# A two-layer trunk on 8 cores: the input read transposed and split before its norm, the root applied to the products, and the first stage put in another order

## The chip, the cores and the metric

The kernel runs as one program on the 8 NeuronCores of one Trainium2 chip, without any exchange between cores. Its time is the device time in microseconds (us) of the slowest core. The kernel before took 452.93 us as the median of 3 runs (451.88 to 464.66). In the text TensorE is PE (its weight loads PEld), VectorE is DVE, ScalarE is ACT, GpSimd is POOL, SyncE is SP.

## The reference

One sequence of 512 tokens with 1024 features passes two layers. Cut to what matters here, with the shapes of this case:

```python
h = x                                              # 512 x 1024
for layer in range(2):
    y = rms_norm(h, gains[layer][0])               # y = h * root(h) * gain, root = 1/sqrt(mean(h^2) + 1e-6)
    if layer == 0: y = attn_ssm_mixer(y, ...)      # y @ w_in (1024 x 2848), attention + state space, @ w_out
    else:          y = chunked_gmlp(y, ...)
    h = h + rms_norm(y, gains[layer][1])
    h = h + rms_norm(swiglu_ffn(rms_norm(h, gains[layer][2]), ...), gains[layer][3])
```

In layer 0 the product with `w_in` is cut into queries (512 columns), compressed keys and values (KC, 2 x 128), selected and window keys (KS, 2 x 128), their values with gate and dt columns (VV, 288), the input of a causal convolution (XBC and C, 8 x 128) and z (Z, 512). The root of a token is one number per row of `h`, so `(h * root * gain) @ w = root * ((h * gain) @ w)`: it can be applied to the input or to each product.

## The kernel before

Each core computes 64 tokens of the output; two neighbouring cores share a chunk of 128 tokens, and each works out that chunk (the last, "own" one) with the up to 384 tokens before it, a window of 512 tokens in four tiles of 128.

**The stream of weights.** All weights lie in HBM as 219 units of 128 x 1024 fp32 (512 KB), in the order in which they are used: VV (3 units), KC (2), KS (2), Q (4), W1 (8), XBC (6), C (2), Z (4), OUT0 (8), then both feed-forward parts and the second mixer (180). SP loads them in that order (`load`, L372) into slots of a ring: 11 slots up to Z (unit u lies in slot u mod 11), 28 afterwards. A load waits until the unit that had the slot before is used up (`unit_used`), and SP waits in order.

**Split products.** To keep fp32 accuracy, a unit is split into a rounded part and the rest: ACT makes the rounded part (`hi`, L448, six slots `whi`), DVE (`lo`, L869) or POOL (`lo`, L771) subtracts it. The input is split likewise (`whole_hi`, `whole_lo`), and three products hi x hi, lo x hi, hi x lo add up in PSUM (L1327 to L1329 with 512 columns, L1338 to L1340 with 288 or 512). W1 and everything from the second half of layer 1 on is multiplied unsplit.

**The first stage, tile by tile.** Per tile of 128 tokens: ACT squares and sums (L456), DVE adds eps, POOL takes the power -0.5 (L765), DVE multiplies by root and gain (L886; the gain row is spread over the partitions by two products, L1368), PE transposes (L1346), ACT and DVE split the transposed tile (L466, L893). Then PE multiplies in the order VV, KC, KS, Q. From dt (part of VV) DVE and ACT work out the decays of the state space in many small steps on 128 x 32 tiles (`sm`, L921 to L952), with two small products between (cums, L1386, L1387). ACT copies the keys (L513) and, behind them, the queries (`prob`, L518); PE transposes the queries (L1410); ACT and DVE split them (L526, L988). DVE adds the position terms to the compressed keys (`blocks`, L963); PE multiplies them by W1 in two halves, y = 0 and y = 1 (L1402), with the transposed queries between; ACT and DVE add two parts of the result (t, L532 and L994), PE transposes it (L1519). Behind that come, interleaved, the six XBC and two C units with their convolutions on DVE (`conv`, four dependent steps, L1011 and L1014), the scores, softmax and values of 16 heads (`add_bias` L1033, `scale` L1042, `attend` L1467), and the state space.

**What sets the order.** There is no scheduler: each engine's program is written out by hand, in order, with semaphores. An engine that waits holds up all that stands behind it on that engine. The order of ACT around the queries is keys of kind 0, split of XBC 0, keys of kind 1, split of XBC 1, queries, splits of XBC 2 and 3, transposed queries.

**From the first feed-forward on** PE and the stream run side by side; the last part multiplies 64 tokens, unsplit, as units land (L1476).

Of the kernel before, what the change touches and what calls it, by code (L numbers as in the profile page):

```python
# [9 lines left out]


# [25 lines left out]
U_VV = 0  # L37
U_KC = U_VV + 3
U_KS = U_KC + 2
# [13 lines left out]
U_END = U_DN1 + FT  # L53
W_SLOTS = 6
# [5 lines left out]
WARM_START, WARM_GAIN, WARM = 5, 7, 12  # L60
# [6 lines left out]
NEXT_GAINS = ((0, 2), (1, 0), (1, 2))  # L67
COLS = 32 + 8 + 4 + 64 + KT * len(NEXT_GAINS)
# [8 lines left out]
ON_POOL = [0, 2, *range(U_XBC, U_OUT0 + 4), U_OUT0 + 5]  # L77
# [27 lines left out]
def build(nc, x, gains, stream, cols, w2, dt_bias, a_log, d_skip, ln_w, ln_b, w_s, key_pad, cmp_pad, valid, pick, b_s, out):  # L105
# [25 lines left out]
    pick_t = at("pick_t", [P, HALF])  # L131
    cols_t = at("cols_t", [P, COLS])
    conv_w, conv_b, norm_w, pe2 = cols_t[:, 0:32], cols_t[:, 32:40], cols_t[:, 40:44], cols_t[:, 44:108]
    next_gain = cols_t[:, 108:COLS].rearrange("p (m k) -> p m k", k=KT)
    dtb, alog, dsk = at("dtb", [P, HEADS]), at("alog", [P, HEADS]), at("dsk", [P, HEADS])
    bs_t = at("bs_t", [P, 4])
    valid_t, cpad = at("valid_t", [P, TT]), at("cpad", [P, 32])
# [26 lines left out]
    low_tiles = [at(f"low{i}", [P, UNIT], f32r, where=where) for i, where in enumerate(unit_at)]  # L164
    tail_at = base[0]
# [8 lines left out]
    xw = at("xw", [P, OWN, D_MODEL], where=x_at)  # L174
# [4 lines left out]
    hn2 = at("hn2", [P, 2, D_MODEL])  # L179
    conv_acc, cT = at("conv_acc", [P, 2, SEQ], where=hn_at), at("cT", [P, 2, SEQ], where=hn_at + 2 * SEQ)  # L180
    dec, Mt = at("dec", [P, HEADS, P], where=hn_at), at("Mt", [P, HEADS, P], where=hn_at + HEADS * P)
    pad0 = at("pad0", [P, SEQ], where=base[0] + 2 * SEQ)
    gain_row = at("gain_row", [1, D_MODEL], where=base[0])
    prob, probT = at("prob", [P, 3, SEQ]), at("probT", [P, 2, SEQ])
    vN = at("vN", [P, TT, 256])
    x_junk = at("x_junk", [P, D_MODEL], bf16, where=base[0])
# [38 lines left out]
    with ctx:  # L225
        ps = ctx.enter_context(nc.psum_tensor("ps", [P, 8, 512], f32))

        def sem(name):
# [14 lines left out]
        xsq_done, xn_done, x_tr, whole_hi_done, whole_lo_done = (  # L243
            sem("xsq_done"), sem("xn_done"), sem("x_tr"), sem("whole_hi_done"), sem("whole_lo_done"))
# [54 lines left out]
        CONSTS = 16 * 9  # L299
# [3 lines left out]
        B_KEYS = (7, 0)  # L303
# [5 lines left out]
        def xbc_bank(j):  # L309
            return (7, 5, 6)[j % 3]  # L310
# [29 lines left out]
        R_X, R_Y, R_ROWS, R_H, R_LN = 0, TT, (6, 8, 11, 13), (7, 9, 12), 10  # L340
# [12 lines left out]
        def _(sp):  # L353
# [39 lines left out]
            window(2)  # L393
            window(3)
            sp.dma_start(cols_t[:], cols[:, :]).then_inc(consts_loaded, 16)
            for dst, src in ((dtb, dt_bias), (alog, a_log), (dsk, d_skip)):
                sp.dma_start(dst[:], src[0:1, :].broadcast_to([P, HEADS])).then_inc(consts_loaded, 16)
            sp.dma_start(valid_t[:], valid[:, :]).then_inc(consts_loaded, 16)
            sp.dma_start(pad0[:], key_pad[0:1, :].broadcast_to([P, SEQ])).then_inc(consts_loaded, 16)
            sp.dma_start(cpad[:], cmp_pad[0:1, :].broadcast_to([P, 32])).then_inc(consts_loaded, 16)  # L400
            sp.dma_start(pick_t[:], pick[:, :]).then_inc(consts_loaded, 16)
            sp.dma_start(bs_t[:], b_s[:, :]).then_inc(consts_loaded, 16)
            for u in range(3, R_SLOTS):
                load(u)
# [3 lines left out]
            for u in range(R_SLOTS, first_turn):  # L408
                if u == first_keys + K_SLOTS + X_SLOTS + F_SLOTS:
# [30 lines left out]
        def _(act):  # L440
# [19 lines left out]
            def x_square(t):  # L460
                act.wait_ge(x_loaded[t], 16)
                square(x_junk[:], h[:] if t == OWN else xw[:, t, :], stat[:, 0, t:t + 1], xsq_done, t + 2, D_MODEL)

            def x_hi(t):
                act.wait_ge(x_tr, t + 1)
                nc.scalar.activation(whole_hi[:, :, t * P:t * P + P],  # L466
                                     ps[:, 2 * t:2 * t + 2, :].rearrange("p b (k n) -> p (b k) n", n=P),
                                     ACT.Copy).then_inc(whole_hi_done, 1)

            for i in range(2):  # L470

                act.wait_ge((x_half_loaded, x_loaded[0])[i], 16)
                square(x_junk[:, 0:512], xw[:, 0, 512 * i:512 * i + 512], stat[:, 0, 4 * i:4 * i + 1], xsq_done, i + 1, D_MODEL)
            x_square(1)
            hi(0)
            x_hi(0)
            hi(1)
            hi(2)
            x_hi(1)
            x_square(2)  # L480
            x_square(3)
            x_hi(2)
            x_hi(3)
            hi(3)


            act.wait_ge(unit_used, U_KC)
            nc.scalar.activation(gates[:], ps[:, OWN, 256:256 + N_GATE], ACT.Exp, scale=-1.0).then_inc(decay_act, 1)
            hi(4)
            act.wait_ge(decay_dve, DT_IN)  # L490
            nc.scalar.activation(sm[:, 2, :], sm[:, 1, :], ACT.Exp).then_inc(decay_act, 1)
            act.wait_ge(consts_loaded, CONSTS)
            nc.scalar.activation(sm[:, 3, 0:8], alog[:], ACT.Exp).then_inc(decay_act, 1)
            hi(5)
            act.wait_ge(decay_dve, DT_W)
            nc.scalar.activation(sm[:, 5, :], sm[:, 4, :], ACT.Ln).then_inc(decay_act, 1)
            hi(6)
            for y in range(2):
                act.wait_ge(unit_used, U_KC + y + 1)
                nc.scalar.copy(cT[:, y, :], ps[:, 5 + y, :]).then_inc(c_out, 1)  # L500
                hi(7 + y)
                if y == 0:
                    act.wait_ge(decay_dve, CUMS_READ)
                    nc.scalar.activation(sm[:, 9, 24:32], sm[:, 8, 24:32], ACT.Exp, scale=-1.0).then_inc(decay_act, 1)
                    act.wait_ge(decay_dve, SUFFIX_DONE)
                    nc.scalar.activation(sm[:, 11, 0:24], sm[:, 12, 0:24], ACT.Exp).then_inc(decay_act, 1)
            hi(9)
            hi(10)
            for kind in range(2):
                act.wait_ge(unit_used, U_KS + kind + 1)  # L510
# [1424 lines left out]
```

## Time and profile before

| | |
|---|---|
| median of 3 runs | 452.93 us |
| profiled execution | 452.73 us, slowest core 7, span 451.0 us (cores 444.8 to 451.0) |
| busy: PE, DVE, ACT, POOL | 405.0 us (90%), 247.3 (55%), 204.9 (45%), 68.6 (15%) |
| DMA | 121.25 MB, mean 269 GB/s, 219 loads of 512 KB from the stream |
| granted TensorE clock, mean of the span | 0.975 of full on core 7 |

The profile is one execution, the slowest of its cores (7) in the trace. A row of the timeline gives start, duration, engine, line, operation, output <- inputs, shape, count, and in brackets how long the engine had been idle and who released it. The two slices of the profile that matter most: PE is busy nearly throughout up to 345 us, except from 62 to 67.5 us; DMA moves 70 to 110 GB/s between 79 and 124 us and about 330 GB/s behind that.

### The profile page before, as it was taken

Reading aid. Unit: us, or ns where it says so; the run is one execution under the profiler, and the core shown is the slowest. Engines: PE = TensorE matmul, PEld = TensorE weight load, DVE = VectorE, ACT = ScalarE, POOL = GpSimd, SP = SyncE. Lnnn points to the kernel's source line nnn. Section 1 sums busy time; section 2 is a strip of 40 time slices with the busy share of each in tenths; the row PEclk is TensorE's granted clock in tenths of the full one; section 3 lists DMA queues with packets and bytes.
Section 4 is the critical chain, followed back from the end, with each engine's and each line's share of the span. In section 5 each row is a group of like instructions: output and inputs, shape, how many; then the busy total and the mean of one; then the engine's idle time right before and its main releaser. Section 6 shows DMA issues by size and latency. Waiting matters only on the chain.

```text
span 451.0 us, 5586 instructions; the slowest of 8 cores (444.8 to 451.0 us)
## 1 busy us (share of the span) xinstructions
PE 405.0 (90%) x2062; PEld 270.1 (60%) x2062; DVE 247.3 (55%) x391; ACT 204.9 (45%) x338; POOL 68.6 (15%) x66
## 2 busy tenths in 40 slices
PE   7899959999999899999999999999999877766864
PEld 4798836788887668788888787874334211111210
DVE  2647935659967959999999798773102100000001
ACT  4646345415469539888776878751103100000000
POOL 1710029324204830200000000200000000000000
PEclk9999997999999989999999999999999999997899
DMA  7796297422269986999999999999999999999991
GB/s 215 236 317 213 94 274 246 111 70 93 93 193 303 340 241 217 332 337 330 249 343 339 334 311 321 338 327 293 336 321 341 317 324 328 341 297 327 330 329 58
DMA packets 36064, 121.25 MB, mean 269 GB/s; under 512 B 5314, under 2 KB 6466, under 8 KB 35907
## 3 DMA queue, kind: packets, MB, share of 16 engines
q1 hardware_dynamic: 36036, 120.88, 83.7%
q8 instruction: 17, 0.28, 0.3%
q14 instruction: 11, 0.09, 0.1%
HBM read 120.60 MB, written 0.26 MB: 268 GB/s over the span
## 4 chain that ended last, share of the span: by engine, by line
PE 63%; issue 23%; DVE 6%; DMA 4%; ACT 1%; POOL 1%; SPq 1%; POOLq 0%; DVEq 0%; ACTq 0%
PE ps L1483 9%; PE ps L1485 9%; PE ps L1484 8%; PE ps L1476 7%; PE ps L1327 5%; PE ps L1329 4%; PE ps L1328 4%; DMA raw<-in_stream 4%; PE ps L1447 1%; PE ps L1402 1%; PE ps L1338 1%; PE ps L1340 1%; PE ps L1339 1%; PE ps L1467 1%; DVE low L869 1%
## 5 line engine op out<-in xcount | busy, mean ns | idle before, releaser
L448 ACT ACTIVATE whi<-raw 128x1024 fp32r<-128x1024 f32 x113 | 113.4, 1058 | 29.4 <-DMA raw<-in_stream 13.5
L869 DVE TENSOR_TENSOR low<-raw,whi 128x1024 fp32r<-128x1024 f32 x94 | 110.5, 1231 | 7.4 <-ACT whi L448 7.3
L1476 PE MATMUL ps<-raw,y_own 128*64 128x512 f32 x240 | 59.9, 608 | 16.3 <-DMA raw<-in_stream 15.2
L1483 PE MATMUL ps<-whi,yhi 128*128 128x512 f32 x136 | 55.2, 406 | 1.6 <-DVE ylo L1047 0.7
L771 POOL TENSOR_TENSOR low<-raw,whi 128x1024 fp32r<-128x1024 f32 x19 | 45.7, 2421 | 68.3 <-ACT whi L448 68.3
L1485 PE MATMUL ps<-whi,ylo 128*128 128x512 f32 x136 | 53.7, 395 | 0.0
L1484 PE MATMUL ps<-low,yhi 128*128 128x512 f32 x136 | 53.5, 393 | 0.0
L765 POOL TENSOR_TENSOR rst<-stat,half 128x1 f32<-128x1 f32 x13 | 9.0, 711 | 261.3 <-DVE stat L1197 128.1
L1476 PEld LDWEIGHTS ps<-raw,y_own 128*64 128x64 f32 x240 | 14.2, 135 | 55.1 <-DMA raw<-in_stream 35.9
L1327 PE MATMUL ps<-whole_hi,whi 128*128 128x512 f32 (+1 forms) x96 | 36.3, 378 | 0.0
L1329 PE MATMUL ps<-whole_hi,low 128*128 128x512 f32 (+1 forms) x96 | 35.6, 371 | 0.0
L1328 PE MATMUL ps<-whole_lo,whi 128*128 128x512 f32 (+1 forms) x96 | 35.6, 371 | 0.0
L1476 PE MATMUL ps<-raw,hid_own 128*64 128x512 f32 x88 | 26.3, 708 | 9.6 <-DMA raw<-in_stream 9.6
L1258 DVE SCALAR_TENSOR_TENSOR prod<-ps,rst,act_out 128x256 f32<-128x256 f32 x5 | 2.4, 485 | 54.9 <-ACT act_out L712 54.9
L1483 PEld LDWEIGHTS ps<-whi,yhi 128*128 128x128 f32 x136 | 25.5, 188 | 9.1 <-issue 2.0
L1194 DVE TENSOR_TENSOR rows_gained<-ps,rows_gained 128x512 f32<-128x512 f32 x2 | 1.4, 692 | 50.7 <-ACT junk L456 50.7
L1485 PEld LDWEIGHTS ps<-whi,ylo 128*128 128x128 f32 x136 | 25.7, 189 | 5.7
L1484 PEld LDWEIGHTS ps<-low,yhi 128*128 128x128 f32 x136 | 25.7, 189 | 4.9
L712 ACT ACTIVATE act_out<-ps,rst 128x256 f32<-128x256 f32 x5 | 2.4, 473 | 54.1 <-PE ps L1476 54.1
L1476 PEld LDWEIGHTS ps<-raw,hid_own 128*64 128x64 f32 x88 | 6.4, 156 | 28.2 <-issue 27.9
L456 ACT ACTIVATE junk<-ps 128x512 bf16<-128x512 f32 x6 | 3.6, 600 | 36.9 <-PE ps L1476 35.8
L1327 PEld LDWEIGHTS ps<-whole_hi,whi 128*128 128x128 f32 x96 | 18.1, 188 | 3.6 <-issue 0.6
(273 smaller groups left out, 651.8 us busy)
## 6 DMA issues: line engine op xcount, KB each, us to landing
raw<-in_stream SPq DMA_DIRECT2D x219, 512.0 KB, 18.6
xw<-in_x SPq DMA_DIRECT2D x2, 512.0 KB, 8.5
rows_gained<-in_gains SPq DMA_DIRECT2D x2, 512.0 KB, 14.6
lnw_bc<-in_ln_w SPq DMA_DIRECT2D x1, 1024.0 KB, 9.9
xw<-in_x SPq DMA_DIRECT2D x2, 256.0 KB, 4.2
h<-in_x SPq DMA_DIRECT2D x1, 512.0 KB, 11.3
ws<-in_w_s SPq DMA_DIRECT2D x1, 512.0 KB, 7.9
rows_gained<-in_gains SPq DMA_DIRECT2D x4, 128.0 KB, 16.9
```

The lines of the kernel that those rows point to most:

```text
L448: nc.scalar.activation(whi[:, PLACE[k] % W_SLOTS, :], raw_tiles[raw_slot(k)][:], ACT.Copy).then_inc(hi_done, 1)
L765: nc.gpsimd.tensor_tensor(dst, mean, half[0:mean.shape[0], :], ALU.pow).then_inc(rstd_done, 1)
L771: nc.gpsimd.tensor_tensor(low_tiles[raw_slot(k)][:], raw_tiles[raw_slot(k)][:], whi[:, PLACE[k] % W_SLOTS, :].bitcast(f32), ALU.subtract). ...
L869: V_.tensor_tensor(low_tiles[raw_slot(k)][:], raw_tiles[raw_slot(k)][:], whi[:, s, :].bitcast(f32), ALU.subtract).then_inc(lo_done, 1)
L1327: T.matmul(out_ps, w_hi, y_hi, start=(kt == 0), stop=False)
L1328: T.matmul(out_ps, w_hi, y_lo, start=False, stop=False)
L1329: last = T.matmul(out_ps, w_lo, y_hi, start=False, stop=(kt == KT - 1))
L1338: T.matmul(out_ps, whole_hi[:, kt, tok], w_hi, start=(kt == 0), stop=False)
L1476: last = T.matmul(ps[HALF * hf:HALF * hf + HALF, bank, :], operands[hf], raw_tiles[raw_slot(k)][:, 512 * hf:512 * hf + 512], start=first, ...
L1483: T.matmul(o, y[0], w_hi, start=first, stop=False)
L1484: T.matmul(o, y[0], w_lo, start=False, stop=False)
L1485: return T.matmul(o, y[1], w_hi, start=False, stop=last_k)
```

## The change

- The window comes from HBM transposed (`x_cols`, four loads of 512 KB, 256 features x 512 tokens each). ACT multiplies by the gain and rounds (`whole_high`), DVE makes the rest (`whole_low`), for each of 8 blocks of 128 features; there is no norm and no PE transpose ahead of it. The transposed window lies in ring slots 7 to 10, so the loads of units 7 to 10 (Q) wait until it was read.
- KC becomes units 0 and 1, VV units 2 to 4. PE starts with KC as pieces of the window come, then VV, KS, Q. No splits of these units are left on POOL.
- The sum of squares: ACT squares the 8 blocks, DVE adds them (7 additions of 128 x 512), PE sums over the partitions (4 products with one column), DVE and POOL take the root for all 512 tokens at once; PE spreads it over the partitions, ACT copies it to `rstd_row`.
- Each product is multiplied by the root: dt and values per token, queries and gates within operations that were there before, KC (2), KS (2) and XBC/C (8) by DVE multiplications with `rstd_row`, KS and XBC/C in place in PSUM.
- Nine constants come in one array (128 x 268) as the first load. Those that POOL makes stand behind the root in its program. The own tile of x for the residual is a load of its own, ahead of unit C 0.
- The orders of ACT, DVE and PE are rewritten.

```diff
 # SP
-            sp.dma_start(gain_row[:], gains[0, 0:1, :]).then_inc(norm_gain_loaded, 16)
-            for c, signal in ((slice(0, 512), x_half_loaded), (slice(512, D_MODEL), x_loaded[0])):
-                sp.dma_start(xw[:, 0, c], x[0:P, c]).then_inc(signal, 16)
-            window(1)
-            for u in range(3):
+            sp.dma_start(cols_t[:], cols[:, :]).then_inc(cols_loaded, 16)
+            load(U_KC)
+            for i in range(KT // 2):
+                sp.dma_start(xT[:, 2 * i:2 * i + 2, :].rearrange("p k n -> p (k n)"),
+                             x_cols[i]).then_inc(xt_loaded[i], 16)
+                if i == 0:
+                    load(U_KC + 1)
+            for u in range(U_VV, U_KS):
                 load(u)
...
+            sp.wait_ge(whole_lo_done, KT)
+            sp.wait_ge(sq_done, KT)
+            for u in range(XT_SLOT, R_SLOTS):
                 load(u)
 # ACT
+            def whole_high(kt):
...
+                act.wait_ge(xt_loaded[kt // 2], 16)
+                nc.scalar.activation(whole_hi[:, kt, :], xT[:, kt, :], ACT.Identity,
+                                     scale=next_gain[:, 3, kt:kt + 1]).then_inc(whole_hi_done, 1)
...
+            keys_hi(0)
             act.wait_ge(unit_used, U_Q + 4)
             act.wait_ge(dist_done, 2 + HEADS)
-            nc.scalar.copy(prob[:, 0, :], ps[:, 1, :]).then_inc(q_copied, 1)
-            hi(21)
-            hi(22)
+            nc.scalar.mul(prob[:, 0, :], ps[:, 1, :], rst[:, 0, OWN:OWN + 1]).then_inc(q_copied, 1)
+            hi(U_XBC)
+            hi(U_XBC + 1)
+            keys_hi(1)
+            hi(U_XBC + 2)
+            hi(U_XBC + 3)
 # DVE
+            def whole_low(kt):
+                dve.wait_ge(whole_hi_done, kt + 1)
...
+                V_.scalar_tensor_tensor(whole_lo[:, kt, :], xT[:, kt, :], next_gain[:, 3, kt:kt + 1],
+                                        whole_hi[:, kt, :].bitcast(f32), ALU.mult, ALU.subtract).then_inc(whole_lo_done, 1)
...
+            def keys_scale(kind):
+                dve.wait_ge(unit_used, U_KS + kind + 1)
+                V_.tensor_tensor(ps[:, B_KEYS[kind], :], ps[:, B_KEYS[kind], :], rstd_row[:],
+                                 ALU.mult).then_inc(keys_scaled, 1)
...
             def conv(j):
...
+                n, row = (SEQ, rstd_row[:]) if j < 6 else (P + HALO, rstd_row[:, halo])
+                step(V_.tensor_tensor(src[:, 0:n], src[:, 0:n], row, ALU.mult))
 # PE
+            for pair in range(KT // 2):
+                for y in range(2):
+                    for kt in (2 * pair, 2 * pair + 1):
+                        last = first_columns(y, kt)
...
             vv_tile(0)
-            x_transpose(2)
             vv_tile(1)
-            x_transpose(3)
             vv_tile(2)
+            pe.wait_ge(sq_added, KT - 1)
+            for t in range(TT):
+                last = T.matmul(ps[:, B_ROW, t:t + 1], sq_sum[:, t * P:t * P + P], ones[:, 0:1], start=True, stop=True)
+            last.then_inc(sq_summed, 1)
             vv_tile(3)
```

How the order moves at the places of the prediction. ACT around the keys (khi), the queries (prob) and the first splits of XBC (raw_87, 88, 89, 79 are slots 8, 9, 10, 0), before:

```order
L513 CAST khi<-ps 64x512 x4
L448 ACTIVATE whi<-raw_87 128x1024
L513 CAST khi<-ps 64x512 x4
L448 ACTIVATE whi<-raw_88 128x1024
L518 COPY prob<-ps 128x512
L448 ACTIVATE whi<-raw_89 128x1024
L448 ACTIVATE whi<-raw_79 128x1024
L526 ACTIVATE q_even<-ps 64x128
```

and of the change, from the second exponential of the decays (L498) on (slots 8, 9, 10, 0 are raw_80, 81, 82, 72 here):

```order
L498 ACTIVATE sm<-sm 128x24
L504 CAST khi<-ps 64x512 x4
L510 ACTIVATE prob<-ps,rst 128x512
L446 ACTIVATE whi<-raw_80 128x1024
L446 ACTIVATE whi<-raw_81 128x1024
L504 CAST khi<-ps 64x512 x4
L446 ACTIVATE whi<-raw_82 128x1024
L446 ACTIVATE whi<-raw_72 128x1024
L521 ACTIVATE q_even<-ps 64x128
```

The queries stand ahead of all splits of XBC and of the second keys now; the transposed queries (q_even) stand behind four splits and the second keys.

DVE from the decays' last step ahead of cums (two small products of PE, whose result the steps `sm<-sm,ps` read) to the second half of the keys' position terms (blk), before (low_113 to low_115 are splits):

```order
L944 TENSOR_TENSOR sm<-sm 128x32
L869 TENSOR_TENSOR low_113<-raw_85,whi 128x1024
L948 TENSOR_SCALAR sm<-ps 128x32
L950 TENSOR_TENSOR sm<-sm,ps 128x24
L951 TENSOR_TENSOR sm<-sm,ps 128x16
L952 TENSOR_TENSOR sm<-sm,ps 128x8
L869 TENSOR_TENSOR low_114<-raw_86,whi 128x1024
L963 TENSOR_TENSOR blk<-cT,cols_t 64x8x31 x8
L869 TENSOR_TENSOR low_115<-raw_87,whi 128x1024
```

and of the change (low_108 to low_110 are the splits of Q 1 to 3):

```order
L962 TENSOR_TENSOR sm<-sm 128x32
L864 TENSOR_TENSOR low_108<-raw_80,whi 128x1024
L908 TENSOR_TENSOR blk<-cT,cols_t 64x8x31 x8
L914 TENSOR_TENSOR ps<-ps,rstd_row 128x512
L864 TENSOR_TENSOR low_109<-raw_81,whi 128x1024
L864 TENSOR_TENSOR low_110<-raw_82,whi 128x1024
L970 TENSOR_SCALAR sm<-ps 128x32
L972 TENSOR_TENSOR sm<-sm,ps 128x24
L973 TENSOR_TENSOR sm<-sm,ps 128x16
L974 TENSOR_TENSOR sm<-sm,ps 128x8
L908 TENSOR_TENSOR blk<-cT,cols_t 64x8x31 x8
```

The four small steps on cums stood ahead of all position terms; now the first eight of these, a scaling of keys and the splits of Q 1 to 3 stand ahead of them. At a convolution the scaling by the root (L1003) is a new instruction in front of the first step (L1008), which waits for it.

## Rows read from the trace of the kernel before

**Rows 1.** Busy time by stretch, core 7: PE, PEld, DVE, ACT, POOL, PEclk, DMA, GB/s.

```profile
120.00:130.00 10.00, 10.00 (x74) 8.71 (x74) 9.61 (x25) 6.35 (x13) 0.00 (x0) 1.00 0.40 121
275.00:345.00 70.00, 69.24 (x364) 39.67 (x362) 29.74 (x48) 27.49 (x52) 4.60 (x5) 1.00 1.00 326
345.00:451.00 106.00, 74.40 (x280) 18.11 (x280) 6.41 (x15) 6.56 (x18) 1.09 (x2) 0.94 0.91 296
```

**Rows 2.** Timeline, ACT: two landings, first keys, split of XBC 0, transposed queries.

```profile
8.14 1.06 ACT L456 ACTIVATE x_junk<-xw 128x1024 bf16<-128x1024 f32 x1 [0.79 <-DMA xw<-in_x]
13.76 1.06 ACT L448 ACTIVATE whi<-raw 128x1024 fp32r<-128x1024 f32 x1 [0.16 <-DMA raw<-in_stream]
47.59 2.40 ACT L513 CAST khi<-ps 64x512 fp32r<-64x512 f32 x4 [1.17 <-PE ps L1329]
62.32 1.06 ACT L448 ACTIVATE whi<-raw 128x1024 fp32r<-128x1024 f32 x1 [12.33 <-DMA raw<-in_stream]
69.28 0.26 ACT L526 ACTIVATE q_even<-ps 64x128 fp32r<-64x128 f32 x1
```

**Rows 3.** Chain that ended last: query transposes, second W1 half (start, us).

```profile
67.53 1.12 PE ps L1410 x4
68.65 6.13 PE ps L1402 x32
```

**Rows 4.** Timeline, PE: VV tiles 2 and 3, KC, cums, first W1 half, transposes.

```profile
24.09 0.38 PE L1338 MATMUL ps<-whi,whole_hi 128*128 128x288 f32 x1
30.54 0.40 PE L1327 MATMUL ps<-whole_hi,whi 128*128 128x512 f32 x1
41.46 0.31 PE L1386 MATMUL ps<-sm,upper 128*128 128x32 f32 x2
58.37 3.67 PE L1402 MATMUL ps<-raw,blk 128*62 128x256 f32 x32
80.37 0.45 PE L1519 MATMUL ps<-ident,t 62*128 62x62 f32 x4
124.47 0.60 PE L1467 MATMUL ps<-ident,prob 128*128 128x128 f32 x4
```

**Rows 5.** Busy time of PE by stretch, then PEclk, DMA share, GB/s.

```profile
72.00:74.00 2.00, 2.00 (x14) 0.57 0.66 238
156.00:158.00 2.00, 0.46 (x4) 1.00 1.00 344
158.00:160.00 2.00, 1.85 (x7) 0.77 0.99 336
```

**Rows 6.** Timeline, DVE: small steps, split, position terms, the sum t, scale.

```profile
37.88 0.19 DVE L944 TENSOR_TENSOR sm<-sm 128x32 f32<-128x32 f32 x1
42.76 1.22 DVE L869 TENSOR_TENSOR low<-raw,whi 128x1024 fp32r<-128x1024 f32 x1
43.89 4.43 DVE L963 TENSOR_TENSOR blk<-cT,cols_t 64x248 f32<-64x248 f32 x8
74.20 2.10 DVE L992 TENSOR_TENSOR sm<-sm 128x24 f32<-128x24 f32 x1
76.33 0.68 DVE L994 TENSOR_TENSOR t<-ps,t 62x512 f32<-62x512 f32 x1
117.35 1.95 DVE L1042 TENSOR_SCALAR prob<-prob,gates,att 128x512 f32<-128x512 f32 x1
123.69 0.55 DVE L1042 TENSOR_SCALAR prob<-prob,gates,att 128x512 f32<-128x512 f32 x1
```

**Rows 7.** Timeline, POOL: a constant, five splits, one split.

```profile
22.79 1.27 POOL L803 TENSOR_TENSOR d<-d,pad 128x512 f32<-128x512 f32 x1
66.95 11.66 POOL L771 TENSOR_TENSOR low<-raw,whi 128x1024 fp32r<-128x1024 f32 x5 [1.15 <-ACT whi L448]
116.64 2.38 POOL L771 TENSOR_TENSOR low<-raw,whi 128x1024 fp32r<-128x1024 f32 x1 [3.97 <-ACT whi L448]
```

**Rows 8.** Page, section 6: the loads (KB each, median us to landing).

```profile
raw<-in_stream SPq DMA_DIRECT2D x219, 512.0 KB, 18.6
```

More of the change, by code:

```diff
@@ L102, in slot_before, with build @@
     return earlier[-1] if earlier else None
-def build(nc, x, gains, stream, cols, w2, dt_bias, a_log, d_skip, ln_w, ln_b, w_s, key_pad, cmp_pad, valid, pick, b_s, out):
+def build(nc, x, x_cols, gains, stream, cols, w2, ln_w, ln_b, w_s, key_pad, out):
     from contextlib import ExitStack
@@ L470, in _ @@
[L470 to L487, printed above, removed]
@@ new lines, in _ @@
+            hi(U_KC)
+            whole_high(0)
+            whole_high(1)
+            hi(U_KC + 1)
+            for kt in range(2, KT):
+                whole_high(kt)
+            for k in range(U_VV, U_KS):
+                hi(k)
+            for kt in range(KT):
+                x_square(kt)
+            hi(U_KS)
+            hi(U_KS + 1)
+            act.wait_ge(unit_used, U_KS)
+            act.wait_ge(own_scales, 1)
+            nc.scalar.activation(gates[:], ps[:, OWN, 256:256 + N_GATE], ACT.Exp,
+                                 scale=rst[:, 0, 4:5]).then_inc(decay_act, 1)
@@ L498, in _ @@
[L498 to L510, printed above, removed]
+            for r in range(1, 4):
+                hi(U_Q + r)
+            act.wait_ge(decay_dve, CUMS_READ)
+            nc.scalar.activation(sm[:, 9, 24:32], sm[:, 8, 24:32], ACT.Exp, scale=-1.0).then_inc(decay_act, 1)
+            act.wait_ge(decay_dve, SUFFIX_DONE)
+            nc.scalar.activation(sm[:, 11, 0:24], sm[:, 12, 0:24], ACT.Exp).then_inc(decay_act, 1)
@@ L511, in _, with keys_hi @@
+            def keys_hi(kind):
+                act.wait_ge(keys_scaled, kind + 1)
                 for g in range(GROUPS):
@@ L593, in _ @@
                     act.wait_ge(unit_used, U_Z + 4)
-                    nc.scalar.activation(zN[:], ps[:, B_Z, :], ACT.Tanh, scale=0.5).then_inc(z_tanh, 1)
+                    nc.scalar.activation(zN[:], ps[:, B_Z, :], ACT.Tanh, scale=rst[:, 0, 5:6]).then_inc(z_tanh, 1)
                     act.wait_ge(ssm_seg, 1)
@@ L922, in _ @@
-            step(V_.tensor_scalar(sm[:, 1, :], sm[:, 0, :], -1.0, None, ALU.mult))
-            V_.tensor_tensor(sm[:, 1, :], sm[:, 1, :], sm[:, 0, :], ALU.min).then_inc(decay_dve, 1)
-            lo(4)
-            V_.tensor_scalar(cols_t[:, 0:40], cols_t[:, 0:40], 0.5, None, ALU.mult).then_inc(conv_halved, 1)
-            for t in range(TT):
-                V_.tensor_copy(vN[:, t, :], ps[:, t, 0:256]).then_inc(v_out, 1)
-            step(V_.tensor_scalar(gates[:], gates[:], 1.0, None, ALU.add))
@@ new lines, in add_squares @@
+            def add_squares(kt):
+                dve.wait_ge(sq_done, kt + 1)
+                if kt > 1:
+                    dve.wait_ge(sq_added, kt - 1)
+                V_.tensor_tensor(sq_sum[:], sq[:, 0, :] if kt == 1 else sq_sum[:], sq[:, kt, :],
+                                 ALU.add).then_inc(sq_added, 1)
+            lo(U_KC)
+            whole_low(0)
+            whole_low(1)
+            lo(U_KC + 1)
+            for kt in range(2, KT):
+                whole_low(kt)
+            for k in range(U_VV, U_KS):
+                lo(k)
@@ new lines, in _ @@
+            for kt in range(1, KT):
+                add_squares(kt)
+            lo(U_KS)
+            dve.wait_ge(sq_summed, 1)
+            V_.tensor_scalar(stat[:, 0, 0:TT], ps[:, B_ROW, 0:TT], 1.0 / D_MODEL, RMS_EPS, ALU.mult,
+                             ALU.add).then_inc(mean_ready, 1)
+            lo(U_KS + 1)
+            dve.wait_ge(rstd_done, R_X + 1)
+            V_.tensor_scalar(rst[:, 0, 4:5], rst[:, 0, OWN:OWN + 1], -1.0, None, ALU.mult)
+            V_.tensor_scalar(rst[:, 0, 5:6], rst[:, 0, OWN:OWN + 1], 0.5, None, ALU.mult).then_inc(own_scales, 1)
@@ new lines, in _ @@
+            dve.wait_ge(row_out, 1)
+            for y in range(2):
+                dve.wait_ge(unit_used, U_KC + y + 1)
+                step(V_.tensor_tensor(cT[:, y, :], ps[:, 5 + y, :], rstd_row[:], ALU.mult))
+            step(V_.tensor_scalar(gates[:], gates[:], 1.0, None, ALU.add))
+            V_.reciprocal(gates[:], gates[:])
+            dve.wait_ge(decay_act, SP_EXP)
+            V_.tensor_scalar(sm[:, 4, :], sm[:, 2, :], 1.0, None, ALU.add).then_inc(decay_dve, 1)
+            dve.wait_ge(decay_dve, DT_W)
```

292 lines of the change are left out of this document (123 added, 169 removed).

## The prediction

> **What bounds the kernel now.** I read the windows first. From 345 to 451 us the loads move 296 GB/s at a share of 0.91 while PE works 74 of 106 us, and from 275 on their share is 1.00: the last part goes at the pace of the stream. But between 120 and 130 us the share is 0.40 while PE is busy throughout [rows 1]: there the loads wait for slots, that is, for PE. So the stream doesn't set when the tail starts; what PE gains or loses up to the end of the attention moves everything behind it by as much. I then followed the chain of waits to where PE last stood still. It names the transposes of the queries at 67.53 [rows 3]. The first half of W1 is over at 58.37 + 3.67 = 62.04 [rows 4]; PE then idles 5.5 us. The timeline of ACT shows why: it stood 12.33 us idle until 62.32 for the landing of XBC 0, whose split is ahead of the copy of the queries [rows 2]. The idle has a second price: the second half of W1 takes 6.13 us [rows 3], where the same 32 products took 3.67. The granted clock is still 0.57 on average in 72 to 74 [rows 5], so it stood at its lower level (1.2 GHz) from 67.53 to about 73.7, which is 3.1 us of lost work. The transposes of t, the mark I compare by, stand at 80.37 [rows 4].
>
> **The start.** Landings are read from ACT: 1.06 MB at 8.14, 2.62 MB at 13.76 [rows 2], 0.28 MB per us or 1.87 us a unit. In the new order the constants and KC 0 (0.66 MB) are there at about 7, the first quarter of x at 8.6, all of x and KC (3.3 MB) at 16. Two steps of ACT at 0.6 for half a row, with the rest on DVE 0.7, put the first product at 10.1. I assume the lower clock for as long as after the idle at 67.53, 6.2 us, so until 16.3: 12 products of 512 columns at 0.455, waiting once for the split of KC 1, to 15.6, then 36 at 0.2275 (48 took 10.92 from 30.54 to 41.46 [rows 4]): KC is done at 24.1, bound by PE, not by landings. VV's 96 products at 0.134 (48 took 6.45 from 24.09 to 30.54 [rows 4]) and the 4 sums and 2 spreads of the root, 0.4, end at 37.4. Before, VV and KC ended at 41.46. The removed norm, PE transposes and POOL splits lay in that time; the squares (8 on ACT) and 7 additions on DVE are costed at nothing, since VV's 13 us cover about 8 us of them; without that cover they would hold the root, needed only at 37.4.
>
> **The decays, now ahead of the keys.** From 37.7 DVE has 8 steps of the decays ahead of cums at 0.19 [rows 6], 1.5; the halved columns and three steps on gates and exponentials, 0.8; four values, 1.4 (half the 0.68 of 512 columns from PSUM each [rows 6]); two KC scalings, 1.5; 5 more small steps, 1.0 with waits; splits of Q 0 to 3 at 1.13 from start to start (42.76 to 43.89), 4.6; eight position terms, 4.46 (start 43.89, 4.43 long); a scaling of keys, 0.7; four steps on cums, 0.75: 16.9 with small gaps. That gives 54.6. A stop by POOL comes on top. DVE's step at 74.20 took 2.10 us where the same kind took 0.19 at 37.88 [rows 6], and POOL was in a run of five splits of 2.33 each, with a boundary at 66.95 + 4 x 2.33 = 76.3, where it let go [rows 7]. POOL's constants (1.27 for one at 22.79 [rows 7]) are moved behind the root, to about 35 to 40, beside these steps. Between nothing and one whole constant, 0 to 1.3, I take 1.1, near the upper end, since several dependent steps are exposed: DVE is done at 55.7. The Trainium skill ("SBUF — State Buffer", section "Who interferes with whom") says that a VectorE instruction with two SBUF inputs and a GpSimd one that reads SBUF exclude each other, the second waiting until the first is done, which speaks against this move. The pair of rows at 74.20 agrees; if every one of the constants held DVE for its length, the time would be about 450.8.
>
> **From KS to the transposed t.** PE: KS 48 products, from 37.4 with gaps to 49.2. Q (24 products, 5.5) waits for the last two splits and ends at 56.3, the first half of W1 at 60.3 (3.67 and a gap). ACT: exponentials of cums 0.3, keys 0 2.40 [rows 2], then the copy of the queries: 58.9, so the queries no longer wait for the stream and PE's transposes follow W1 at 60.3 without idling; the 5.5 us and the low clock go. What is late next stands on ACT: from 58.9 two splits of XBC (1.06 [rows 2]) to 60.9, keys 1 to 63.3, two splits to 65.3, eight q of 0.26 [rows 2] to 67.7, two splits to 69.7, its part of t to 70.2. These splits of XBC are there in time if they land as they did: the loads of XBC 0 to 2 are released early, XBC 3 takes slot 0, freed when the first W1 unit is used at about 57.5. DVE finishes q at 70.2 and has the small step of 74.20 before its part of t: 0.2 to 2.1 as POOL's run of splits stands, I take 1.3; then 0.68 [rows 6] and the transposes of t at 72.4: 80.37 - 72.4 = **8.0 earlier**. PE has come to the place at 70.1 (60.3 + 1.12 for the query transposes, 3.67, and 5 for what stood between 74.78, the end of W1's second half, and 80.37 [rows 3, 4]), so it idles 2.3 us. In the same trace, PE was busy 0.46 of 156 to 158, and the clock was 0.77 in 158 to 160 [rows 5], with about 3 us at the lower level; I charge **1.5** (bounds 0 and 3.1, the loss behind the 5.5 us idle; the 2 us idle is nearer).
>
> **The convolutions.** Eight scalings of PSUM by the root are added on DVE: 6 of 0.7 (0.68 for 512 columns [rows 6]) and 2 of 0.25, 4.7 us. The first two run while DVE waits for PE. The others lie in the attention, where DVE is busy 9.61 of 10 us and PE all 10 [rows 1]: 3.4 us with little slack. But POOL's split at 116.64 takes 2.38, to 119.02, and a scale of DVE beside it takes 1.95 instead of 0.55 [rows 6, 7]: whatever DVE is late up to 119.02 is in part absorbed by a hold that ends then in any case. From 0 to 3.4, I take **0.9** of idle at attend's transposes (124.47 [rows 4]), nearer the lower end for that hold.
>
> **The sum.** -8.0 + 1.5 + 0.9 = -5.6, against the profiled execution's 452.73 (span 451.0 and 1.7 around it): **447.1 us**. The median of the runs, 452.93, lies 0.2 above that execution, which I neglect. The tail from 345 on should keep its 106 us.
>
> **Rivals.** (1) *The small stops don't come*: POOL holds neither cums nor the step ahead of t, and PE's wait before t is too short to lower the clock. The transposes of t come at 70.0: -10.4 + 0.9 gives 443.2. For it: neither stop has been seen at its new place. Against: the same step was held in the trace, by the same splits. (2) *DVE becomes the bound of the attention*: nothing absorbs the scalings, 3.4 instead of 0.9, and PE's pauses lower the clock once more, 1.5: 451.1, no change. For it: 9.61 of 10. Against: the hold up to 119.02. (3) *The change moves the start but not the end*: if the stream could not deliver earlier, the tail would take back the gain, about 452. Against: the share of 0.40 at 120 to 130, and that slots are given back earlier when PE is. (4) *Slower, a wait on the stream in the place of the old one*: the queries' transposed splits now stand behind the split of XBC 3 on ACT. A load takes a median of 18.6 us from issue to landing [rows 8]. Released at 57.5, XBC 3 lands at 76, ACT's q come 10.7 us later than 65.3, the transposes of t at 83.1, 2.7 later than before; with the idle of PE costing 3.1 by the clock and 0.9 behind, 452.73 + 2.7 + 3.1 + 0.9 = 459.4. It costs from a landing 7.8 us after the release on, and makes the kernel slower than before past about 12 us. Against: the median is that of a full queue; here few loads are under way, and at the start units landed every 1.87 us [rows 2].
>
> **How the numbers follow.** The forecast has 0.45, about 444 to 449.5 by its bounds; rival 1 0.25, 441.5 to 444.5; rival 2 0.13; rival 3 0.10; rival 4 0.07. The range 442.0 to 452.0 takes in the forecast, rivals 1 and 2 and half of rival 3, and leaves out rival 4 and the ends. 2%, about what can be told from no change here, is 9.1 us: 443.9 and 462.0. Faster by more: 0.20 of rival 1 and 0.05 of the forecast, 0.25. Slower by more: less than half of rival 4, 0.03. Within: 0.72.
>
> **What would show it.** First product near 10, VV done near 37, last step on cums near 55.7 with a stop of DVE beside POOL's constants; query transposes right behind W1's first half near 60 with the clock at its upper level; transposes of t near 72 behind a short idle of PE; the split of XBC 3 on ACT without idle ahead of it; a pause of PE of about 1 us at attend's transposes; 106 us behind the first unit of the tail. A wait of ACT on a landing ahead of q, or PE behind `conv` for more than 3 us in the attention, would make the forecast wrong; so would a tail that grows by what the front gains.

## The result, and the profile after

The changed kernel took 449.83 us as the median of 17 runs (447.79 to 464.99). Against the kernel before in the same rounds the ratio is **0.9925, 95% interval 0.9901 to 0.995**: 0.75% faster, some 3.4 us, where the sum had -5.6. (In some executions the cores of one die or both run at a lower granted clock, whatever the kernel, and take longer, as in the 464.99 here; every ratio, and every time of the experiments, leaves those out.) The profiled execution took 448.45 us, 4.3 less than that of before, with core 5 the slowest (446.7; cores 439.6 to 446.7).

Busy time by stretch, core 5, with the columns of [rows 1]:

```profile
120.00:130.00 10.00, 9.61 (x62) 7.73 (x61) 8.63 (x25) 4.95 (x11) 0.00 (x0) 1.00 0.45 128
275.00:345.00 70.00, 68.78 (x350) 37.89 (x352) 27.97 (x45) 25.18 (x45) 4.05 (x4) 1.00 1.00 324
345.00:446.70 101.70, 70.20 (x268) 15.52 (x264) 5.24 (x11) 5.73 (x15) 1.10 (x2) 0.97 0.90 296
```

As in [rows 1]: the loads have slack at 120 to 130 and the end goes at the pace of the stream, 296 GB/s in both. The gain stands in front of that. PE of core 5 (first product, W1's halves with the query transposes between, transposes of t, one scores product, one product of XBC 1):

```profile
12.69 0.77 PE L1353 MATMUL ps<-whole_hi,whi 128*128 128x512 f32 x1 [8.02 <-DVE whole_lo L871]
58.85 3.67 PE L1406 MATMUL ps<-raw,blk 128*62 128x256 f32 x32
62.46 0.66 PE L1414 MATMUL ps<-ident,prob 128*128 128x128 f32 x4
63.05 3.67 PE L1406 MATMUL ps<-raw,blk 128*62 128x256 f32 x32
75.75 0.59 PE L1523 MATMUL ps<-ident,t 62*128 62x62 f32 x4 [3.35 <-DVE t L991]
76.87 0.63 PE L1438 MATMUL ps<-klo,q_even 128*128 128x512 f32 x1
79.39 0.40 PE L1324 MATMUL ps<-whole_hi,whi 128*128 128x512 f32 x1
```

The query transposes follow W1's first half without idle, and the second half takes 3.67 instead of the 6.13 of [rows 3]. But PE now stands 3.35 us ahead of the transposes of t, and behind that a product of 512 columns takes 0.63 instead of 0.40 until 79.4: the idle before W1's second half has become an idle behind it. The clock of the same core (PE busy, then PEclk, DMA share, GB/s) is at its lower level from 76 on:

```profile
76.00:78.00 2.00, 2.00 (x8) 0.50 0.94 322
78.00:80.00 2.00, 2.00 (x7) 0.67 0.94 377
```

ACT of core 5, from the copy of the queries to t:

```profile
60.27 0.69 ACT L510 ACTIVATE prob<-ps,rst 128x512 f32<-128x512 f32 x1
60.86 1.05 ACT L446 ACTIVATE whi<-raw 128x1024 fp32r<-128x1024 f32 x1
63.37 1.06 ACT L446 ACTIVATE whi<-raw 128x1024 fp32r<-128x1024 f32 x1 [1.47 <-DMA raw<-in_stream]
64.33 2.38 ACT L504 CAST khi<-ps 64x512 fp32r<-64x512 f32 x4
66.74 2.01 ACT L446 ACTIVATE whi<-raw 128x1024 fp32r<-128x1024 f32 x2
68.77 0.27 ACT L521 ACTIVATE q_even<-ps 64x128 fp32r<-64x128 f32 x1
73.06 0.57 ACT L527 COPY t<-ps 62x512 f32<-62x512 f32 x1
```

The query transposes are done at 63.1, yet ACT comes to q only at 68.77, behind three splits of XBC, one of them 1.47 us late by its landing, and the second keys.

One core is not enough here, since the cores differ by up to 4 us in the changed kernel. So I took the same marks in every core's timeline; a row of this table is the mean of eight starts (us) in the profiled execution:

| kernel | W1's first half | query transposes | transposes of t (idle of PE ahead) | first attend | fifth attend | last group of `root_diag` products |
|---|---|---|---|---|---|---|
| before | 58.7 | 67.9 | 79.8 (0) | 95.96 | 123.84 | 342.8 |
| changed | 56.6 | 60.2 | 73.4 (3.2) | 91.74 | 120.18 | 338.9 |

The last mark lies at the start of the last part, where the stream alone counts. It moved by 3.8, about the measured gain. From it to the last instruction of an engine it takes 102 us in these two executions and 98 to 100 in all later ones, on other chips; the marks ahead of it hardly moved with the chip (338.9 here and 338.7 in run 5 for the same kernel).

### The profile page after: what moved, and what is told of

It reads as the page before. It is cut to its first block, busy times and chain, and to the rows that moved or that the text cites. A ratio compares the mean times of both kernels' runs of the same rounds, so it can differ in the third digit from the quotient of the medians.

```text
span 446.7 us, 5557 instructions; the slowest of 8 cores (439.6 to 446.7 us)
## 1 busy us (share of the span) xinstructions
PE 394.9 (88%) x2042; PEld 264.0 (59%) x2042; DVE 255.4 (57%) x412; ACT 205.4 (46%) x339; POOL 63.6 (14%) x61
## 4 chain that ended last, share of the span: by engine, by line
PE 54%; issue 24%; DVE 15%; DMA 3%; ACT 2%; SPq 0%; POOLq 0%; POOL 0%; DVEq 0%; ACTq 0%
PE ps L1487 9%; PE ps L1489 8%; PE ps L1488 8%; PE ps L1480 7%; DVE low L864 2%; DMA xT<-in_x_cols 2%; DVE conv_acc L1011 2%; PE ps L1335 2%; PE ps L1337 1%; PE ps L1336 1%; PE ps L1451 1%; DMA raw<-in_stream 1%; PE ps L1353 1%; PE ps L1354 1%; PE ps L1355 1%
## 5 line engine op out<-in xcount | busy, mean ns | idle before, releaser
L864 DVE TENSOR_TENSOR low<-raw,whi 128x1024 fp32r<-128x1024 f32 x96 | 112.9, 1231 | 17.0 <-ACT whi L446 16.8
L769 POOL TENSOR_TENSOR low<-raw,whi 128x1024 fp32r<-128x1024 f32 x17 | 41.0, 2425 | 43.9 <-ACT whi L446 43.9
L760 POOL TENSOR_TENSOR rst<-stat,half 128x1 f32<-128x1 f32 x9 | 6.8, 782 | 250.7 <-DVE stat L1194 127.5
L1480 PE MATMUL ps<-raw,hid_own 128*64 128x512 f32 x88 | 25.2, 649 | 10.2 <-DMA raw<-in_stream 10.1
L1324 PE MATMUL ps<-whole_hi,whi 128*128 128x512 f32 (+1 forms) x80 | 30.3, 378 | 0.0
L1325 PE MATMUL ps<-whole_lo,whi 128*128 128x512 f32 (+1 forms) x80 | 29.6, 370 | 0.0
L1326 PE MATMUL ps<-whole_hi,low 128*128 128x512 f32 (+1 forms) x80 | 29.6, 369 | 0.0
L1480 PEld LDWEIGHTS ps<-raw,hid_own 128*64 128x64 f32 x88 | 5.2, 141 | 29.5 <-issue 29.5
L454 ACT ACTIVATE junk<-ps 128x512 bf16<-128x512 f32 x6 | 3.6, 600 | 38.2 <-PE ps L1480 37.1
L1487 PE MATMUL ps<-whi,hidhi 128*128 128x512 f32 x44 | 17.3, 394 | 0.0
## 6 DMA issues: line engine op xcount, KB each, us to landing
xT<-in_x_cols SPq DMA_DIRECT2D x4, 512.0 KB, 11.1
lnw_bc<-in_ln_w SPq DMA_DIRECT2D x1, 1024.0 KB, 11.1
```

The costliest lines, as they stand in the source:

```text
L769: nc.gpsimd.tensor_tensor(low_tiles[raw_slot(k)][:], raw_tiles[raw_slot(k)][:], whi[:, PLACE[k] % W_SLOTS, :].bitcast(f32), ALU.subtract). ...
L864: V_.tensor_tensor(low_tiles[raw_slot(k)][:], raw_tiles[raw_slot(k)][:], whi[:, s, :].bitcast(f32), ALU.subtract).then_inc(lo_done, 1)
L1324: T.matmul(out_ps, w_hi, y_hi, start=(kt == 0), stop=False)
L1325: T.matmul(out_ps, w_hi, y_lo, start=False, stop=False)
L1326: last = T.matmul(out_ps, w_lo, y_hi, start=False, stop=(kt == KT - 1))
L1480: last = T.matmul(ps[HALF * hf:HALF * hf + HALF, bank, :], operands[hf], raw_tiles[raw_slot(k)][:, 512 * hf:512 * hf + 512], start=first, ...
```

## The experiments

They ran on other chips of the same kind. On that of runs 1 to 8 there is one time of the kernel before to compare with, 450.06 us, so a ratio to it is only as good as that one run; on that of runs 9 and 10 there are four, 449.1 to 452.0. So the marks, means of eight cores as above, decide.

**1. ACT's order alone, in the kernel before**

```diff
                     ...khi...
-                hi(U_XBC + kind)
             ...copy of the queries...
+            hi(U_XBC)
+            hi(U_XBC + 1)
```

> The kernel before, with ACT's order alone changed: second keys and the copy of the queries ahead of the splits of XBC 0 and 1; the input, its norm and all other orders stay. Theory A (what the change gained came from ACT's order): the query transposes follow the first half of W1 at about 62.1 instead of 67.5, the second half takes 3.7 instead of 6.1 us, the transposes of t come at 75 to 77 instead of 80, and the time falls by 3 to 5 us, ratio 0.989 to 0.994, as much as the whole change. Theory B (it came from the earlier start, the input without its norm): ratio 0.997 to 1.0.

Measured: 448.18 us (447.72 to 448.72). PE of its slowest core, 0:

```profile
59.53 3.67 PE L1403 MATMUL ps<-raw,blk 128*62 128x256 f32 x32
63.14 0.66 PE L1411 MATMUL ps<-ident,prob 128*128 128x128 f32 x4
78.55 0.69 PE L1520 MATMUL ps<-ident,t 62*128 62x62 f32 x4 [4.33 <-DVE t L995]
79.16 0.80 PE L1434 MATMUL ps<-khi,q_even 128*128 128x512 f32 x1
```

The same picture as in the changed kernel: no idle ahead of the query transposes, but one ahead of t, and products at the lower clock behind it. Means: transposes of t at 75.8, 4.0 earlier than before; last mark 340.7, **2.0 earlier: half of what the change gained**, with no change of the input at all. The time is 0.996 of 450.06, between what the two theories asked for.

**2. The changed kernel with the old order of ACT**

```diff
             keys_hi(0)
+            hi(U_XBC)
+            keys_hi(1)
+            hi(U_XBC + 1)
             ...copy of the queries...
-            hi(U_XBC)
-            hi(U_XBC + 1)
-            keys_hi(1)
```

> The changed kernel, with ACT's order of before at this place (keys 0, split of XBC 0, keys 1, split of XBC 1, then the copy of the queries). Theory A: the copy ends near 66.8 instead of 61, PE idles some 4 us ahead of the query transposes and the second half of W1 runs at the lower clock; the transposes of t come at 77 to 80 and the gain is gone, ratio to the kernel before 0.997 to 1.005. Theory B: the front's gain stays, ratio 0.992 to 0.995.

Measured: 448.84 and 449.55. PE of core 3:

```profile
66.88 1.11 PE L1414 MATMUL ps<-ident,prob 128*128 128x128 f32 x4 [4.43 <-ACT prob L513]
67.92 5.95 PE L1406 MATMUL ps<-raw,blk 128*62 128x256 f32 x32
```

The old idle and the slow second half are back. The times, 0.997 and 0.999 of 450.06, would fit Theory A. But the last mark is at 340.8, 1.9 later than the changed kernel and still 2.0 ahead of the kernel before: neither theory alone. Order and front each were worth about 2 us of the last mark, and together they make the change's 3.8.

**3. The changed kernel with the transposed queries and t earlier on ACT**

```diff
             ...copy of the queries...
             hi(U_XBC)
-            hi(U_XBC + 1)
             keys_hi(1)
-            hi(U_XBC + 2)
-            hi(U_XBC + 3)
+            hi(U_XBC + 1)
             ...q_even, q_odd...
-            hi(23)
-            hi(24)
             ...copy of t...
+            for k in (U_XBC + 2, U_XBC + 3, 23, 24): hi(k)
```

> The changed kernel with ACT's part of the transposed queries, and of t, ahead of the splits of XBC 2 to 5 (XBC 1 still ahead of them). Theory C (PE's 2.5 to 3.9 us idle ahead of the transposes of t, and the low clock behind it, are what the forecast lacks): these transposes come about 3 us earlier, the idle is under 1 us, no products at the lower clock follow, ratio 0.980 to 0.986 to the kernel before. Rival D (the splits of XBC that are pushed back are late in their turn, or DVE bounds the attention, so the gain is given back behind): ratio 0.990 to 0.994, with PE waiting on splits of XBC 1 to 3 or on DVE between 80 and 125 us.

Measured: **442.35 us** (440.58 to 443.19), 0.983 of 450.06. Theory C holds in the time and in the clock, though the step is smaller than it had: the transposes of t come at 71.4, 2.0 earlier instead of 3, the idle ahead of them is 1.0 in every core, and no products at the lower clock follow; the first attend comes at 87.6 instead of 91.7, the last mark at 334.75, 4.2 earlier than the changed kernel. No split of XBC is waited for by PE. DVE and PE of core 2 show what is left (the first row is PE at Q 2):

```profile
55.09 0.50 PE L1335 MATMUL ps<-whi,whole_hi 128*128 128x512 f32 x1 [0.99 <-DVE low L864]
70.33 1.51 DVE L989 TENSOR_TENSOR sm<-sm 128x24 f32<-128x24 f32 x1
72.61 0.46 PE L1523 MATMUL ps<-ident,t 62*128 62x62 f32 x4 [1.03 <-DVE t L991]
```

The small step is now what PE waits for: it takes 1.51 and ends at 71.84, as a split of POOL ends at 71.80. PE's other wait, 1.0 us at Q 2, is for a split of DVE, and was there in the changed kernel as well.

**4. PE kept busy at the start**

```diff
-WARM_START, WARM = 12, 12
+WARM_START, WARM = 44, 12
```

> The changed kernel with 44 instead of 12 products on the identity at the start, so that PE is busy from 1.9 to about 9.5 us. Theory E (the start is bound by PE's low clock): the first products run at the upper clock, KC and VV are done 1.5 to 2.5 us earlier, ratio 0.987 to 0.989. Rival F (the start is bound by the landing of x and of the units, or what is gained is lost at the wait for XBC 1 on ACT): KC earlier, the transposes of t not by more than 0.5, ratio 0.991 to 0.994.

Measured: 444.17 to 446.53, where the changed kernel itself took 445.37 to 447.63 (run 5, on this chip). Rival F, as far as the marks go: in four cores (1, 2, 3 and 6) no product of KC ran at the lower clock any more, but VV began at 22.1 to 24.1 us there, and at 22.3 in core 6 of the changed kernel, with the low clock until 13.1. On the mean of the cores VV began at 23.8 against 23.6 in run 5, and t's transposes came at 73.1 against 73.2. What PE saves it spends waiting for pieces of x and their splits (another 0.8 us of idle at 12.5 in cores 1 and 6).

**5. The changed kernel itself on this chip**

> The changed kernel itself, beside the three others and the kernel before on one chip, since the tail's length differs between chips by some 3 us. Every theory: ratio 0.990 to 0.995; the last part (from the transposes behind the second layer's middle on) as long as in the others.

Measured: 446.25 us (445.37 to 447.63), 0.9915 of 450.06; transposes of t at 73.2, last mark 338.7, 0.2 earlier than in the first execution. The start differs between cores as before: first products at 9.5 to 11.1 (9.5 to 12.7 in the first execution; 13.6 to 14.6 in the kernel before).

**6. The kernel before with the early order**

```diff
                     ...khi of both kinds...
-                hi(U_XBC + kind)
             ...copy of the queries...
-            hi(21)
-            hi(22)
+            hi(U_XBC)
             ...q_even, q_odd...
-            hi(23)
-            hi(24)
             ...copy of t...
+            for k in range(U_XBC + 1, U_XBC + 6): hi(k)
```

> The kernel before, with ACT's order alone changed as in the best order so far: second keys, copy of the queries, split of XBC 0, transposed queries, t, and only then the splits of XBC 1 to 5. The input, its norm and all other orders stay as before. Theory G (nearly all that there is to gain lies in ACT's order, and the input without norm adds little once the queries don't wait): the transposes of t come at 71 to 73, no products at the lower clock follow, ratio 0.978 to 0.985, within 0.004 of the changed kernel with the same order. Theory H (front and order each give their part, as the first runs had it, about 2 us each in the marks): 2 us later than the changed kernel with this order, ratio 0.985 to 0.989.

Measured: **442.21 us** (441.6 to 442.83), against 442.35 for the changed kernel with this order. Theory G. ACT, DVE and PE of core 0:

```profile
58.68 0.59 ACT L517 COPY prob<-ps 128x512 f32<-128x512 f32 x1 [3.04 <-PE ps L1337]
62.19 1.06 ACT L448 ACTIVATE whi<-raw 128x1024 fp32r<-128x1024 f32 x1 [2.92 <-DMA raw<-in_stream]
63.15 0.26 ACT L524 ACTIVATE q_even<-ps 64x128 fp32r<-64x128 f32 x1
68.09 0.18 DVE L989 TENSOR_TENSOR sm<-sm 128x24 f32<-128x24 f32 x1
68.30 0.68 DVE L991 TENSOR_TENSOR t<-ps,t 62x512 f32<-62x512 f32 x1
72.05 0.46 PE L1516 MATMUL ps<-ident,t 62*128 62x62 f32 x4
```

Here t is ready 3.1 us before PE needs it (0.8 to 3.3 in the eight cores); no core's PE has an idle of 0.6 us or more from 21 us to the attention. The transposes of t come at 72.1, the last mark at 334.6 (334.75 in run 3): **ACT's order alone is worth 8.2 us of the last mark, more than twice the whole change.** With this order the new input starts W1 1.7 us earlier (56.8 against 58.6). PE's wait for t takes 1.0 of that, and between the first and the fifth attend 0.6 more is lost, to the convolutions' scalings of the next run: worth nothing in the end.

**7. The convolutions without the scaling**

```diff
-                step(V_.tensor_tensor(src[:, 0:n], src[:, 0:n], row, ALU.mult))
```

> The changed kernel without the eight scalings ahead of the convolutions (the root is left out of XBC and C). If their price is what the trace of the changed kernel shows between the first and the fifth attend (28.44 against 27.88 us before): that stretch is 27.9 again, and the time falls by 0.5 to 0.6 us, ratio to the kernel before lower by 0.001 than the changed kernel. If DVE bounds the attention (rival 2 of the prediction): 2.5 to 3.4 us, lower by 0.006 to 0.008.

Measured: 445.85 us, 0.4 less than run 5, within the spread of the runs. From the first to the fifth attend it takes 27.88 us, the 27.88 of the kernel before; the changed kernel 28.44. So the eight scalings, 4.7 us of DVE, cost **0.56** (not shown apart in the time, since the cores' starts differ by more). In the changed kernel PE stands 0.4 us at the fifth attend in every core, here and in the kernel before in none; core 5 of the changed kernel:

```profile
121.93 0.55 PE L1471 MATMUL ps<-ident,prob 128*128 128x128 f32 x3 [0.39 <-DVE prob L1039]
```

**8. PE kept busy ahead of the transposes of t**

```diff
             xbc(0)
+            warm_up(28, B_HTR)
             pe.wait_ge(hid_sum, 1)
```

> The changed kernel with 28 products on the identity on PE in the idle time ahead of the transposes of t; the wait itself stays. If the low clock behind the idle costs what the trace shows between the transposes of t and the first attend (18.35 against 16.2 us before): no products at the lower clock there, this stretch back at 16.2 to 16.4, the time down by about 2 us, ratio lower by 0.004 than the changed kernel. If that loss had another cause: no change.

Measured: 444.54 us (443.90 to 447.09), 1.7 below run 5. PE of core 5:

```profile
73.99 3.22 PE L1362 MATMUL ps<-ident 128*128 128x128 f32 x28
77.20 0.45 PE L1524 MATMUL ps<-ident,t 62*128 62x62 f32 x4
78.14 0.40 PE L1437 MATMUL ps<-khi,q_odd 128*128 128x512 f32 x1
```

The transposes of t come no earlier (73.0 in the mean, 73.2 in run 5), but scores take 0.40 at once. From the transposes of t to the first attend it takes 16.2 us in the mean, as before the change; 18.35 in the changed kernel. The low clock behind the idle alone cost **2.1 us**. (The mean of the last mark fell by 2.4 against run 5.)

**9. The early order, and two moves on DVE**

```diff
-            lo(U_Q + 1)
+            for r in range(1, 4):
+                lo(U_Q + r)
             blocks(0)
             keys_scale(0)
-            lo(U_Q + 2)
-            lo(U_Q + 3)
...
-            ...the small step sm 14...
             ...the sum t...
+            ...the small step sm 14...
```

> The changed kernel with ACT's early order of the queries and two more moves on DVE: the splits of Q 1 to 3 ahead of the first position terms (PE stood 1.0 us still at Q 2 in every core), and the small step held by POOL's splits behind the sum t instead of ahead of it (1.5 us in that run). Theory I (the rest of the front's 4 us was lost on DVE's chain between VV and W1 and at that held step): W1 starts 1.0 to 1.3 us earlier than 56.8, the transposes of t come at 70 instead of 71.4, the time falls by 1.2 to 1.6 us against the changed kernel with ACT's order alone (442.35), to about 441. Rival J (ACT's chain of keys and queries, not DVE, sets W1's second half and t): below 0.5 us.

Measured: 440.85 us (440.38 to 441.89); against the kernel before **0.9794, interval 0.9762 to 0.9825**. PE's idle at Q 2 is gone. W1 starts at 54.8 instead of 56.8, t's transposes come at 69.1, the last mark at 332.7, 2.1 earlier than in run 3. Of each of these, 0.7 is not the edit's: VV was done 0.7 earlier in this execution (37.1 against 37.9). Behind the end of VV, W1 comes 1.3 earlier, the most that Theory I asked for, t's transposes 1.5 and the last mark 1.3. DVE and PE of core 7:

```profile
69.10 0.68 DVE L988 TENSOR_TENSOR t<-ps,t 62x512 f32<-62x512 f32 x1
69.70 0.86 DVE L991 TENSOR_TENSOR sm<-sm 128x24 f32<-128x24 f32 x1
69.83 0.46 PE L1522 MATMUL ps<-ident,t 62*128 62x62 f32 x4 [0.55 <-DVE t L988]
```

The step is still held (0.86 instead of 0.19), but nobody waits for it. Only with DVE's order as well does the new input pay: 1.9 us of the last mark against run 6. (These moves were not tried in the kernel before; in run 6 its PE had no wait for DVE there that they could shorten.)

**10. The same, with POOL's constants ahead of the root**

```diff
-            ...pool.wait_ge(mean_ready, R_X + 1) and the root...
             ...constants mneg to slopes...
+            ...pool.wait_ge(mean_ready, R_X + 1) and the root...
```

> The one before with POOL's constants made ahead of the root in its program, as in the kernel before, so that POOL does nothing beside the decays. If POOL's constants hold DVE by what the changed kernel's rows show (one step on two inputs in SBUF of 0.62 instead of 0.19 us, none of the steps that read PSUM): 0.4 us earlier at most at the first keys, nothing to be seen in the time. If they hold it for their whole length, or as the forecast had it: 1.1 to 4 us.

Measured: 439.93 us (438.93 to 442.05), 0.9777 (0.9729 to 0.9826), not to be told from run 9; the last mark 0.2 earlier. The first keys come 0.5 earlier behind the end of VV (17.5 against 18.0). In the changed kernel, core 5, POOL and DVE at that place:

```profile
40.52 0.61 POOL L789 TENSOR_SCALAR_AFFINE_SELECT d<-d 128x512 f32<-128x512 f32 x1
40.56 0.62 DVE L936 TENSOR_TENSOR sm<-sm,cols_t 128x32 f32<-128x32 f32 x1
41.80 1.66 DVE L941 TENSOR_SCALAR vN<-ps,rst 128x256 f32<-128x256 f32 x4
41.81 1.29 POOL L798 TENSOR_TENSOR d<-d,pad 128x512 f32<-128x512 f32 x1
```

and DVE's same step and values in this run (core 2), with POOL idle:

```profile
38.72 0.19 DVE L937 TENSOR_TENSOR sm<-sm,cols_t 128x32 f32<-128x32 f32 x1
39.49 1.66 DVE L942 TENSOR_SCALAR vN<-ps,rst 128x256 f32<-128x256 f32 x4
```

A step on two inputs in SBUF ended with POOL's instruction (0.62 for 0.19); the values, read from PSUM, took 1.66 beside POOL's 1.29 and 1.66 without it. The Trainium skill ("SBUF — State Buffer", section "Who interferes with whom") has both halves of that: with at most one input in SBUF, and outside its two-port modes, a VectorE instruction doesn't contend with GpSimd; with two it contends with a GpSimd instruction that reads SBUF. These rows agree (0.62 for 0.19 with two inputs in SBUF, 1.66 either way for the values).

## Why the prediction was right or wrong, step by step

- **What bounds it, the start of the tail, the query transposes**: right. ACT's wait for XBC 0 was the stall, and it went: query transposes at 60.2 in the mean (forecast 60.3), W1 at 56.6 (56.3), VV done at 37.7 (37.4), first keys at 55.6 (56.0). KC was done at 23.9 (24.1), but that was luck: run 4 showed that landings and splits set it, not PE's clock. The squares and additions, costed at nothing, held nobody: from 15 us to Q 2 no core's PE stood 0.6 us.
- **The hold by POOL**, 1.1: run 10 makes it 0.5. Too large by 0.6, so the first keys were 0.4 early although VV was done 0.3 late. DVE's other steps were right: from the end of VV to the first keys 17.5 were forecast without the hold, and run 10 took 17.45.
- **Transposes of t, -8.0: the first step that failed.** They came 6.4 earlier in the mean (79.8 to 73.4), 6.1 in core 7 (80.37 to 74.29). The step was "These splits of XBC are there in time": XBC 1 wasn't. ACT waited for its landing in all eight cores, 0.3 to 2.1 us ahead of that split, q began at 66.4 instead of 65.3, and t came 1.0 later than forecast (73.4 for 72.4). Its load was not "released early" either: XBC 1 takes the slot of Q 2, where PE stands 1.0 us for DVE, and in the mean it was issued at 55.4 and landed at 61.0. In the trace of the kernel before it landed at 64.2, so landing "as they did" was no support. That is rival 4's mechanism, two units earlier and a tenth of its size. The other 0.6 is the mark: 80.37 of core 7 was late among the eight, whose mean is 79.8. The small step was held for 1.27, near the 1.3 taken from a range of 0.2 to 2.1.
- **The clock, +1.5: mis-sized.** The idle was 3.2 in the mean instead of 2.3, for t came 1.0 late, and the price 2.1 (run 8). It lay between the two rows at hand, the 2 us idle at 156 (1.5 charged) and the 5.5 us idle (3.1).
- **The convolutions, +0.9**: 0.56 (run 7). Rival 2, 3.4, falls: DVE's lateness comes out only once, at the fifth attend, where PE stands 0.4 us in every core.
- **The sum**: -6.4 + 2.1 + 0.6 = -3.7, and the last mark moved by 3.8. The tail gave nothing back (rival 3 falls): 296 GB/s in both. Rival 1's condition, no clock loss, was not met; run 8 shows its part, 2.1. Rival 4's sum leaves out the split itself, 1.06 behind the landing; with it, it comes to about 460.5, and the wait costs from a landing 6.7 us after the release on. Nothing else hangs on that.
- **What the prediction did not see**: it took the 2.3 us idle ahead of t as what remained, and priced it, instead of asking what stood ahead of q on ACT. Run 3 moved q, and t behind it, ahead of splits that nobody needed yet and gained as much again as the whole change (4.2 us of the last mark); and with that order the new input was worth nothing (run 6) until DVE's order was mended too (run 9). The rows of runs 3 and 6 say where it went: in run 6 PE never waits for DVE between VV and t; in run 3 it stands 1.0 at Q 2 and 1.0 ahead of t, both for DVE, and the scalings take 0.6 behind that.

Left open: why the first piece of x lands between 7.8 and 11.0 us in different cores; no run varied that. Nor does a run take XBC 1's wait away alone; that it made t late is read from the rows.

## What to carry to other kernels

When a wait is removed, walk along the queue of the engine that waited and ask of each instruction who needs it next: here the transposed queries stood behind splits of XBC 1 to 3 that PE came to more than 10 us later, in the old order as in the new. Price an idle of TensorE with the low clock behind it (here 2.1 us on 3.2 of idle), and test a layout change and an order change apart: each can look like half of the gain, and with a better order the layout's half can vanish. Where the cores differ in the time of a first landing, compare means of marks over all cores, since the slowest core changes from run to run.

## What the runs showed of the hardware

In the twelve profiled executions, between 40 and 200 us, an idle of PE of 0.9 to 1.3 us was never followed by products at the lower clock (66 of them); the idle of 1.9 to 2.0 us in the attention, near 155 us, was in 74 of 96; those of 1.8 to 4.9 us ahead of the transposes of t were in all 40. So idles that look alike in a table of waits can differ in price. The first landings differ between the cores of one execution: the third load of the changed kernel landed between 7.8 and 11.0 us. Its first product, which needs the first three loads, came within 3.2 us in the eight cores; that of the kernel before within 1.0.
